# Sorting prompt tile 1 while the queries are computed

**Profile.** The page is one execution under the profiler, slowest core; times in us unless marked ns, Lnnn a source line. Parts: engine busy times, 40 slices in busy tenths (PEclk is TensorE's granted clock), DMA queues, the critical chain, the costliest instruction groups (busy, mean ns, idle before and its releaser), DMA issues.

```text
span 1981.9 us, 28835 instructions
## 1 busy us (share of the span) xinstructions
PE 1953.9 (99%) x10195; PEld 1664.2 (84%) x10195; DVE 1643.6 (83%) x3148; ACT 977.1 (49%) x2043; POOL 794.6 (40%) x588
## 2 busy tenths in 40 slices
PE   8999999999999999999999999999999999999999
PEld 8977998997888888888888888778888888888887
DVE  3866435779999999999977776889999999999997
ACT  4266333333777787887877872332222222222221
POOL 0334110001333333333355555645555555555552
PEclk9999999999999999999999999999999999999999
DMA  6110312125789989988899999999999999999996
GB/s 265 43 35 1 138 53 106 68 99 181 252 308 330 307 303 315 322 303 291 309 363 379 372 386 409 365 384 395 400 406 400 407 403 406 405 400 402 399 401 220
DMA packets 203222, 581.27 MB, mean 293 GB/s; under 512 B 19920, under 2 KB 57168, under 8 KB 200912
## 3 DMA queue, kind: packets, MB, share of 16 engines
q0 software_dynamic: 73728, 268.47, 36.6%
q1 hardware_dynamic: 60048, 180.12, 24.4%
q10 hardware_dynamic: 69312, 130.97, 17.6%
HBM read 505.03 MB, written 74.45 MB: 292 GB/s over the span
## 4 chain that ended last, share of the span: by engine, by line
PE 85%; DVE 8%; DMA 3%; ACT 1%; issue 1%; SPq 0%; ACTq 0%; POOL 0%; DVEq 0%
PE ps L334 26%; PE ps L335 25%; PE ps L336 25%; PE ps L1509 5%; DMA g_dram<-arena_a 1%; PE ps L1377 1%; PE ps L1464 1%; DMA arena_a<-in_x_sample 1%; DVE w_lo L1083 1%; DMA arena_a<-in_uT 1%; PE ps L1320 1%; DVE arena_b L1065 1%; DVE arena_b L1062 1%; DVE w_raw L1137 1%; DVE ring_b L1173 1%
## 5 line engine op out<-in xcount | busy, mean ns | idle before, releaser
L334 PE MATMUL ps<-v_hi_slots,w_lo 128*128 128x512 f32 x1024 | 399.1, 390 | 4.4 <-DVE w_lo L1211 4.4
L336 PE MATMUL ps<-v_hi_slots,w_lo 128*128 128x512 f32 x1024 | 398.9, 390 | 0.0
L334 PE MATMUL ps<-feat_hi,w_hi 128*128 128x512 f32 (+1 forms) x936 | 361.4, 386 | 3.0 <-DVE feat_lo L993 2.0
L335 PE MATMUL ps<-feat_lo,w_hi 128*128 128x512 f32 (+1 forms) x936 | 352.3, 376 | 0.0
L336 PE MATMUL ps<-feat_hi,w_lo 128*128 128x512 f32 (+1 forms) x936 | 352.1, 376 | 0.0
L711 ACT ACTIVATE w_lo<-arena_a 128x512 fp32r<-128x512 f32 x128 | 80.9, 632 | 491.8 <-PE ps L336 473.5
L821 POOL DMA_INDIRECT ring_a<-in_u_rows,expert_ids x86 | 117.1, 1362 | 339.4 <-DVE ring_a L1173 176.2
L334 PEld LDWEIGHTS ps<-v_hi_slots,w_lo 128*128 128x128 f32 x1024 | 192.6, 188 | 44.8 <-DVE w_lo L1211 4.8
L336 PEld LDWEIGHTS ps<-v_hi_slots,w_lo 128*128 128x128 f32 x1024 | 192.6, 188 | 40.1
L334 PEld LDWEIGHTS ps<-feat_hi,w_hi 128*128 128x128 f32 x936 | 177.8, 190 | 32.1 <-DVE feat_lo L993 2.2
L336 PEld LDWEIGHTS ps<-feat_hi,w_lo 128*128 128x128 f32 x936 | 177.1, 189 | 32.0
(11 more groups left out here) (223 smaller groups left out, 4470.1 us busy)
## 6 DMA issues: line engine op xcount, KB each, us to landing
arena_a<-in_v ACTq DMA_DIRECT2D x121, 512.0 KB, 7.4
w_raw<-in_uT SPq DMA_DIRECT2D x85, 512.0 KB, 6.3
g_dram<-arena_a ACTq DMA_DIRECT2D x64, 512.0 KB, 9.0
gel_dram<-arena_b ACTq DMA_DIRECT2D x120, 256.0 KB, 5.5
w_raw<-gel_dram SPq DMA_DIRECT2D x120, 256.0 KB, 7.4
arena_a<-in_uT SPq DMA_DIRECT2D x43, 512.0 KB, 6.7
w_raw<-in_w_all SPq DMA_DIRECT2D x16, 1024.0 KB, 5.6
arena_b<-g_dram SPq DMA_DIRECT2D x32, 512.0 KB, 10.1
```

What stands on the lines that cost most here:

```text
L334: nc.tensor.matmul(out, lh, rh, start=first, stop=False)
L335: nc.tensor.matmul(out, lh, rl, start=False, stop=False)
L336: return nc.tensor.matmul(out, ll, rh, start=False, stop=last)
```

**Timings so far.**

| what | us |
|---|---|
| time, median of 3 | 1983.16 |
| the profiled execution: its own time, span | 1983.76, 1981.9 |
| TensorE busy | 1953.9 |
| VectorE busy | 1643.6 |
| ScalarE busy | 977.1 |
| TensorE idle, 0 to 20 us | 5.6 |
| TensorE idle, 487 to 600 us | 2.6 |
| TensorE idle, 1950 to 1982 us | 3.9 |

**Computes.**

```python
q = (xc @ wq).astype(jnp.float32).reshape(PEER_CHUNK, PEER_HEADS, 2, PEER_HALF)
s = jnp.einsum('chpe,hpke->chpk', q, sk)
sv, si = lax.top_k(s, PEER_TOPK)
comb = (sv[:, :, 0, :, None] + sv[:, :, 1, None, :]).reshape(PEER_CHUNK, PEER_HEADS, PEER_TOPK * PEER_TOPK)
cv, ci = lax.top_k(comb, PEER_TOPK)
i1 = jnp.take_along_axis(si[:, :, 0], ci // PEER_TOPK, axis=-1)
i2 = jnp.take_along_axis(si[:, :, 1], ci % PEER_TOPK, axis=-1)
e = i1 * PEER_NKEYS + i2
g = jax.nn.softmax(cv, axis=-1)
hid = jnp.einsum('cd,chkd->chk', xc, u[e], preferred_element_type=jnp.float32)
a = jax.nn.gelu(hid, approximate=False) * g
out = jnp.einsum('chk,chkd->cd', a, v[e].astype(jnp.float32))
```

**Change tried.** Tile 1 is sorted head by head in the query stage, one head behind tile 0, from the buffer that ScalarE writes; its last head and its second decode come in slabs 0 to 3 of the up stage. Its scores are neither stored nor loaded, and it has its own buffers for values and indices. The parts in the up stage are 90 instead of 120, over the same 80 slabs. Dots go at 1.875 and then 2.25 a slab, 242 of 256 in the up stage, instead of 1.67 and 2.6 and 249. Besides: 18 warm-up matmuls instead of 9; the low split of weight block 1 ahead of the row sums; the first gates loaded in pieces from slab 92 on; the product of activations and gates for down slab 2 made in up slab 126; tile 0's table flip two products later in its slab; and the last prompt tile stored in two halves.

```diff
@@ -46,7 +46,7 @@
 ITEMS = 2 * DOTS
-PARTS = 8 * 15
+PARTS = 6 * 15
@@ -61,7 +61,7 @@
-    return 5 * max(min(e - 3, 78), 0) // 3 + 13 * max(e - 81, 0) // 5
+    return min(15 * max(min(e - 3, 78), 0) // 8 + 9 * max(e - 81, 0) // 4, 242)
@@ -280,16 +283,17 @@
             sem(n) for n in ("a_mul", "a_hi", "a_lo", "v_hi", "v_lo", "a_mm", "acc_done", "acc_ev", "done"))
-        dve_step, zero_v = sem("dve_step"), sem("zero_v")
+        dve_step, zero_v, s1_read = sem("dve_step"), sem("zero_v"), sem("s1_read")
...
         score_tiles = (4, 5, 0, 1, 2, 3)
-        spilled = {1: 0, 2: 1, 3: 2, 5: 3}
-        topk_tiles = (1, 2, 5, 3)
+        spilled = {2: 0, 3: 1, 5: 2, 1: 3}
+        topk_tiles = (2, 5, 3)
         softmax_tiles = (0, 4, 1, 2, 5, 3)
...
         softmax_step[0] = softmax_step[4] = -1
-        flip_slab = {t: softmax_step[t] + 3 if t else 5 for t in range(DT)}
+        softmax_step[1] = 12
+        flip_slab = {0: 5, 1: 15, 2: 36, 3: softmax_step[3] + 3}
@@ -399,7 +403,7 @@
                 sp.wait_ge(s_ev, 6 * h + 6)
-                sp.dma_start(s_dram[h], s_sb[:, h % 2, :, :]).then_inc(s_out[h % 2], 16)
+                sp.dma_start(s_dram[h], s_sb[:, h % 2, 0:3, :]).then_inc(s_out[h % 2], 16)
                 if h in (3, 4):
@@ -424,18 +428,23 @@
                     i = score_unit(q)
-                    if i is not None and i + 2 < 32:
+                    if i is not None and i + 2 < 24:
                         sp.wait_ge(s_read, i + 1)
...
                     load_v(e - v_first)
+                if e in (92, 97, 102):
+                    piece = (e - 92) // 5
+                    sp.wait_ge(par_ev, DT)
+                    sp.wait_ge(gts_ok, 2)
+                    for i in range(2):
+                        sp.wait_ge(g_out[i], 16 * 4 * 2 * (piece + 1))
+                    load_gates(0, piece)
                 if e == v_first + 9:
                     sp.wait_ge(g_out[1], 16 * 4 * (NBLK // 2))
-                    sp.wait_ge(gts_ok, 2)
-                    for piece in range(4):
-                        load_gates(0, piece)
+                    load_gates(0, 3)
                 if e + 6 < NK:
@@ -464,10 +473,14 @@
                 sp.dma_start(out_tiles[DT + s], yt(DT + s)).then_inc(done, 16)
-            for t in range(DT):
+            for t in range(DT - 1):
                 sp.wait_ge(acc_ev, 2 * t + 2)
                 sp.dma_start(out_tiles[t], yf[:, t, :]).then_inc(done, 16)
-            sp.wait_ge(done, 16 * TT)
+            for half in range(2):
+                cols = slice(512 * half, 512 * half + 512)
+                sp.wait_ge(acc_ev, 2 * DT - 1 + half)
+                sp.dma_start(out_tiles[DT - 1][:, cols], yf[:, DT - 1, cols]).then_inc(done, 16)
+            sp.wait_ge(done, 16 * (TT + 1))
@@ -639,6 +652,8 @@
                     act.wait_ge(s_out[h % 2], 16 * (h // 2))
+                if t == 1 and h >= 2:
+                    act.wait_ge(s1_read, h - 1)
                 dst = s_sb[:, h % 2, spilled[t], :] if t in spilled else s_early[:, h, t // 4, :]
@@ -865,13 +880,13 @@
                                                FTh[:, k, :].bitcast(F32), ALU.mult, ALU.subtract).then_inc(ft_lo, 1)
+            w_split_lo(1)
             for t in range(3, TT):
...
                                                accum_out=ss1[:, t:t + 1]).then_inc(sq1_dve, 1)
-            w_split_lo(1)
             dve.wait_ge(sq1, 3)
@@ -1047,12 +1062,12 @@
-            def decode_0(b):
+            def decode_0(si, ci):
                 steps.settle()
-                steps.did(ts(ab_u[:, 0, :], ci_u[b], 3, 15, ALU.logical_shift_right, ALU.bitwise_and))
-                steps.did(ts(ab_u[:, 1, :], ci_u[b], 7, None, ALU.bitwise_and))
-                steps.did(ts(t_u, ci_u[b], 4, 8, ALU.logical_shift_right, ALU.bitwise_and))
-                steps.did(nc.vector.tensor_copy(sif, si_u[b]))
+                steps.did(ts(ab_u[:, 0, :], ci, 3, 15, ALU.logical_shift_right, ALU.bitwise_and))
+                steps.did(ts(ab_u[:, 1, :], ci, 7, None, ALU.bitwise_and))
+                steps.did(ts(t_u, ci, 4, 8, ALU.logical_shift_right, ALU.bitwise_and))
+                steps.did(nc.vector.tensor_copy(sif, si))
                 steps.settle()
@@ -1083,16 +1098,19 @@
             def topk_now(t, h):
-                b = t // 4
-                si, ci = si_u[b][:, h % 4, :, :], ci_u[b][:, 16 * (h % 4):16 * (h % 4) + 16]
-                dve.wait_ge(s_ev, 6 * h + (1 if t == DT else 3))
-                topk_0(s_early[:, h, b, :].rearrange("p (a b) -> p a b", a=2), si)
+                si4, ci4 = (si_1, ci_1) if t == 1 else (si_u[t // 4], ci_u[t // 4])
+                si, ci = si4[:, h % 4, :, :], ci4[:, 16 * (h % 4):16 * (h % 4) + 16]
+                dve.wait_ge(s_ev, 6 * h + score_tiles.index(t) + 1)
+                s = s_sb[:, h % 2, spilled[1], :] if t == 1 else s_early[:, h, t // 4, :]
+                topk_0(s.rearrange("p (a b) -> p a b", a=2), si)
+                if t == 1:
+                    dve.sem_inc(s1_read, 1)
                 topk_1(si, best(t, h))
                 topk_2(ci, best(t, h))
-                if h % 4 == 3:
+                if h == 3 or h == 7 and t != 1:
                     if h == 7 and t == 0:
                         u_split_lo(3)
-                    decode_0(b)
+                    decode_0(si4, ci4)
                     for p in range(2):
@@ -1112,10 +1130,12 @@
                 topk_now(0, h)
+                if h:
+                    topk_now(1, h - 1)
             steps.rewind()
...
             def softmax_first(t):
-                src, e = (cvs[:, t - DT, :, :], gts[:, t - DT, :, :]) if t >= DT else (CV, CE)
+                src, e = (cvs[:, t - DT, :, :], gts[:, t - DT, :, :]) if t >= DT else (CV_1 if t == 1 else CV, CE)
                 if 1 <= t < DT:
@@ -1150,10 +1170,10 @@
                 if r == 12:
-                    decode_0(1)
+                    decode_0(si_u[1], ci_u[1])
                 elif r > 12:
-                    if quad % 2 == 0 and 1 <= t < DT and r == 13:
-                        dve.wait_ge(par_tr, t)
+                    if quad % 2 == 0 and t < DT and r == 13:
+                        dve.wait_ge(par_tr, 1 if t == 2 else t)
                     decode(r - 13, keys_of(t, r - 13, quad % 2))
@@ -1215,8 +1235,15 @@
             for e in range(NK):
+                if e == 0:
+                    topk_now(1, HEADS - 1)
+                if e == 2:
+                    decode_0(si_1, ci_1)
+                    decode(0, keys_of(1, 0, 1))
                 if 3 <= e < NK - 3:
                     u_split_lo(e + 3)
+                if e == 3:
+                    decode(1, keys_of(1, 1, 1))
                 for g in groups_in(e + 2):
@@ -1231,6 +1258,8 @@
                     v_split_lo(e - 124)
+                    if e == 126:
+                        weigh(2)
                 if e == 124:
@@ -1253,7 +1282,8 @@
                     v_split_lo(e + 3)
-                    weigh(e + 2)
+                    if e:
+                        weigh(e + 2)
                 for k in range(n, items_by(e)):
@@ -1263,7 +1293,7 @@
                         v_split_lo(e + 3)
-                    if k == n and e + 2 < NK:
+                    if k == n and 1 <= e < NK - 2:
                         weigh(e + 2)
@@ -1281,7 +1311,7 @@
             pe.wait_ge(zero_v, 2)
-            for i in range(9):
+            for i in range(18):
                 last = mm(ps[:, 7, :], KV_[:, 2 * TOK:2 * TOK + P], KV_[:, 2 * TOK:2 * TOK + 512], start=True, stop=True)
@@ -1529,7 +1559,7 @@
                         gate_table(groups_in(e)[0])
-                    if k == 5:
+                    if k == (7 if e == flip_slab[0] else 5):
                         for t in range(DT):
...
```

More of the change, by code:

```diff
@@ L221, in build @@
         CE = view(B_, 2752, HEADS, TOPK)
-        par = view(B_, 2880, 2, 3, P)
+        par = view(B_, 4864, 2, 3, P)
         eq = view(B_, 3648, 4, TOPK, TOPK)
@@ L228, in build @@
         t_u = iu2[:, 320:384]
+        iu1 = at("topk_u32_1", 24576 + 17408, 192, U32)
+        si_1, ci_1 = view(iu1, 0, 4, 2, TOPK), iu1[:, 128:192]
+        CV_1, IDX_1 = view(poolw, 0, HEADS, TOPK), view(poolw, 128, 2, P)
         vr = view(A_, 0, 4, D)
@@ L1068, in best @@
             def best(t, h):
-                return CV[:, h, :] if t < DT else cvs[:, t - DT, h, :]
+                return (CV_1 if t == 1 else CV)[:, h, :] if t < DT else cvs[:, t - DT, h, :]
             def keys_of(t, p, quad):
                 cols = slice(64 * quad, 64 * quad + 64)
-                return IDX[:, p, cols] if t < DT else idxs[:, t - DT, p, cols]
+                return (IDX_1 if t == 1 else IDX)[:, p, cols] if t < DT else idxs[:, t - DT, p, cols]
             def expert_ids(t, quad):
@@ L1519, in flip_params @@
                 for n in range(2):
-                    nc.tensor.transpose(ps[:, 6, n * P:(n + 1) * P], IDX[:, n, :], ident[:, :])
```

(3 more changed lines are left out.)

**Predicted.** TensorE was taken to bound the kernel almost everywhere, with VectorE setting the pace at the seam between query and up stage. 1983 + 28 delay - 11 given back + 1 for the clock = 2001 us, range 1988 to 2010.

**Outcome.** The kernel now needs 0.84% more time.

The changed kernel took 2000.54 us (median of 4 runs, 1999.61 to 2001.83) against 1984.31 us for the kernel before on the same chip: ratio 1.0084, 95% interval 1.0068 to 1.0100. It is slower by 16 us.

A forecast was written before the change was run, and what follows sets the result against it.

The forecast's parts named there:

- 28 us later at slab 6: Query stage to up stage: VectorE's split of up-slab 6, and TensorE with it, comes 52 - 1.5 - 22 = 28 us later.
- Any new wait is paid in full: Whole kernel: TensorE is busy 1953.9 of 1981.9 us, so every new wait of TensorE adds its full length.
- 11 us given back: Start, slabs after 6, down stage and last store: shorter TensorE waits together win back 11 us.
- The start: Kernel start: earlier weight split saves most of the 2.5 us wait for ScalarE's z copy; longer warm-up saves 1.5 us.
- From slab 6 to the down stage: Up stage after slab 6: fewer sorting parts per slab remove some 2 of 2.6 us that TensorE idles, 487 to 600 us.
- From there to the end: Down stage: preparing its product 2 earlier wins 4 of the 4.4 us wait.
- The halved last store: Kernel end: 1 us won of the 3.9 us that TensorE idles in the last 32 us.
- The seam: Entry to the down stage: product 2 prepared earlier removes 4 of the 4.4 us wait.
- The clock: After the new waits: a lower TensorE clock adds 1 us.

**Why the prediction was right.**

**Main cause, shown.** The changed kernel is slower because tile 1's sorting now stands, in VectorE's program, in front of things that TensorE needs at once in the first slabs of the up stage. With the sorting, its parts and the rate of dots put back as they were and all the rest of the change kept, the kernel took 1977.9 us instead of 2000.5: 22.6 us. Fewer dots in the early slabs are not what won this: the changed kernel with its dots begun at slab 20 took 2004.2 us. With a quarter of the sorting left out (two sorts of 4.8 us and the decode behind them) the changed kernel took 1983.5 us, 17.0 us less, and the wait of 15.2 us in up-slab 5 fell to 0.9 us.

**"28 us later at slab 6": right, by its mechanism.** The prediction counted 52 us more VectorE work in front of the split of slab 6, less 1.5 us, less 22 us of idle time to be filled. Slab 6 began 25.35 us later (513.13 against 487.78 us) in a kernel whose query stage ran 2.9 us earlier (the split of the same weight block at 353.32 against 356.20 us): 28.2 us. From a split early in the query stage to slab 6, VectorE was busy 47.4 us more and idle 19.2 us less. Each is some 3 us under its term (50.5 and 22), and the difference is the same; where VectorE sorts without a break the profile still shows it busy only 4.76 of 5 us (440 to 445 us in the kernel after), so some of what the prediction counted as work shows as idle time.

**"Any new wait is paid in full": right where TensorE has no other work.** Its new waits, 15.2, 4.8, 3.0 and 2.0 us, are 25.0 us. Over the stretch up to slab 6 TensorE idled 23.4 us more than before and ran the same matmuls 4.8 us longer at the lower clock: 28.2 us. The longest wait is booked on tile 0's table flip in slab 5, but the flip is not the cause: with the flip one slab later the wait was 17.1 us, for the split itself, and the time 2004.1 us. Two instructions that follow each other on VectorE were late together; freeing one only shows the other.

**"11 us given back": right in sum, by luck in its terms.** From the two traces:

- The start: 4 us counted, 2.5 for the wait for ScalarE's z copy and 1.5 for the longer warm-up. By that copy's use TensorE was 2.0 us ahead (29.32 against 31.29 us), some 1.5 of it from faster matmuls; the wait itself fell only from 2.48 to 2.04 us. About 0.9 us more was there by 353 us. It arose between 285 and 298 us, where the prediction has no term, and why is open.
- From slab 6 to the down stage: 2 us counted, 2.9 measured (the down stage's first matmul comes 22.45 us later, 1297.86 against 1275.41 us).
- From there to the end: 4 us counted, 5.5 measured. Beside its 4.4 us wait, the kernel before had run at a granted clock of 0.53 from 1290.8 to 1294 us, behind that wait, which by an estimate from these rows is another 1.5 us.
- The halved last store: 1 us counted, nothing measured (from the last matmul's end to the end of the span it is 3.8 us in both).

28.2 - 2.9 - 2.9 - 5.5 = 16.9 us, the difference of the spans. That these add up to 11.3 against 11 is errors of both signs that cancel. Without the sorting the side changes gained 6.5 us by themselves.

**The seam: right size, about half the reason.** The prediction gave the 4.4 us wait at the seam to the down stage to the earlier product for down slab 2. The lower rate of dots is as much a reason. With that product early but the dots at 2.6 instead of 2.25 a slab, TensorE still waited at the seam: 1.6 us with the sorting put back, 2.9 us in the changed kernel with its dots late, 2.5 us with late dots and a quarter of the sorting moved behind slab 6. In the changed kernel this wait is gone.

**What the prediction did not see.** It treated the slabs behind slab 6 as free. They were so for the changed kernel (TensorE busy 79.71 of 80 us from 520 to 600 us), but only just: with two sorts moved to slabs 8 and 10 and the decode to slabs 27 and 29, 14.6 us were won at slab 6 and most lost again behind it, with 7.3 us of waits for one-hot tables and a granted clock of 0.98 from 520 to 600 us, and the kernel took 1994.9 us. Not tried: a place for this work further back. In that kernel TensorE's last wait for gates came at 708 us, and it was busy 180.00 of 180 us from 720 to 900 us; whether the work would fit there, and what order of the gate tables it would need, is open. The Trainium skill, page "Perfetto Trace Analysis", section "Optimization Strategy", says of kernels with several regimes that "performance may be improved by interleaving those regimes"; the runs here bound that: the sorting interleaved into the query stage fitted up to the 19.2 us of idle time that VectorE could fill, and what went over it cost time.

**The clock.** The prediction added 1 us. After its 15.15 us wait TensorE was granted 0.50 of full speed, the lower level of 1.2 GHz, from 511 to 517 us, and in the kernel before 1.00 in that stretch; it ran 4.75 busy us there, so by estimate about 2.4 us were lost to the clock, part of them hidden in the wait for the split. The Trainium skill, page "TensorE: Matmul & The Clock Gate", section "What's actually happening", gives 1.2 GHz for an idle array and 2.4 GHz for a busy one; this trace agrees, 0.50 in the row against 1.00. The clock also fell after the waits of 3.0 and 4.8 us, to 0.83 from 430 to 440 us and to 0.50 from 470 to 475 us. That part cost little: VectorE set the start of slab 6, and a TensorE that came later only waited less for it.

**To carry to other kernels.**

An engine's idle time in a stage is room only for work that ends before the stage's deadline does: add up, in program order, what the other engine waits for, subtract the idle time that can really be filled, and take the rest as delay. Here 47 us of VectorE's work were pulled in front of the deadline and 19 us of idle time could be filled; TensorE came 28 us later, and the kernel was 23 us slower by it. When a wait is booked on one instruction, look at what follows it on the releasing engine before calling it the cause.

**What was not expected.**

The longer warm-up did not delay the first product at all: 18 matmuls instead of 9 ended at 10.0 instead of 7.1 us, the first real one started at 9.85 instead of 9.82 us, and the granted clock from 8 to 15 us rose from 0.76 to 1.00. The second nine ran in time in which TensorE had waited 2.8 us before.
